# Rotary score products of latent attention on rounded high and low parts

## Chip, cores and metric

One NeuronCore of one Trainium2 chip runs the whole program. The metric is the device time of one execution in microseconds. All tensors are 32-bit floats of ordinary (fp32) or rounded (fp32r) kind.

## What is computed

The program is two transformer blocks of different kinds on a sequence of 1024 tokens. The change lies in the latent attention of the second block, 8 heads with 128 plain and 64 rotary dimensions for queries and keys. The rotary key is one row block shared by all heads; the root of each head's key norm scales it.

```python
q = (rmsnorm_2(c_q, q_norm_g) @ w_uq).reshape(B, S, N_HEADS, QK_DIM)
kv = (rmsnorm_2(c_kv, kv_norm_g) @ w_ukv).reshape(B, S, N_HEADS, QK_NOPE + V_DIM)
...
q = rmsnorm_2(q, qk_q_g)
k = rmsnorm_2(k, qk_k_g)
...
q = jnp.concatenate([q[..., :QK_NOPE], apply_rope(q[..., QK_NOPE:], cos, sin)], axis=-1)
k = jnp.concatenate([k[..., :QK_NOPE], apply_rope(k[..., QK_NOPE:], cos, sin)], axis=-1)
...
for s0 in range(0, S, Q_BLOCK):
    e = s0 + Q_BLOCK
    s = jnp.einsum("bqhd,bkhd->bhqk", q[:, s0:e], k[:, :e]).astype(jnp.float32) * scale
    mask = jnp.arange(e)[None, :] <= (s0 + jnp.arange(Q_BLOCK))[:, None]
    p = jax.nn.softmax(jnp.where(mask, s, -jnp.inf), axis=-1).astype(v.dtype)
    outs.append(jnp.einsum("bhqk,bkhd->bqhd", p, v[:, :e]))
```

## The kernel before

The stage is `latent_attention_stage` (L2309). TensorE, VectorE (DVE), ScalarE (ACT), GpSimd (POOL) and the SP queue each have an instruction stream of their own, written by hand in the order in which it runs, and meet only at semaphores. Dimensions lie on partitions, tokens on columns.

Work runs over 64 pairs of head h and query block b (`every`), 8 blocks of 128 rows a head, block b against (b+1)*128 keys. For a pair TensorE makes the scores (`scores`, L2819): for each piece of up to 512 columns a product of the plain parts (L2832) and one of the rotary parts (L2833) into the same bank, both full precision. VectorE masks the diagonal, takes the maximum and makes the bias (`maximum`, L2505). ScalarE takes the exponential with its sum (`probs`, L2658, its row L2664). VectorE scales by the reciprocal (`normalise`, L2514, row L2519). TensorE transposes (L2844), ScalarE copies the transposes to memory on chip (`copies`, L2674), TensorE multiplies by the values (L2858), and VectorE copies the result to the output tile (`outputs`, L2526). TensorE's stream at a pair holds the scores of the next pair, the transposes of the one before and the value products of the one before that.

Between these stand the preparations of the next head g = h + 1. TensorE projects keys, queries and, for two heads at once, rotary queries, each as three products of rounded high and low parts (`split_matmuls`, L51 to L55), all into one bank `pb`, which is free again when ScalarE has evicted the last result (`take_key`, `take_query`, `take_rotary`). The weights are rounded on ScalarE (`high_weights`, L2599) and their remainder is made on VectorE (`low_weights`, L2446). The logarithms and `rates` turn mean squares into reciprocal roots on ScalarE; `scale_keys` (L2488, L2491) and `query_scales` (L2500, L2501) apply them on VectorE in blocks 6 and 7. The rotation of a pair of heads is a copy of swapped halves by the SP queue (`swap`) and three VectorE instructions: `rotate_cos` (L2475) in block 3, `rotate_sin` (L2478) in block 4, `rotate_sum` (L2482) in block 5 of odd heads.

The rotary product covers 128 partitions: `qrot` holds two heads, 64 rows each, and `k_r` of a head is zero in the other head's rows.

```python
pe.matmul(o, q_g[:, hu, b * P:(b + 1) * P], k_g[:, hu, f * 512:f * 512 + w], start=True, stop=False)
mm = pe.matmul(o, qrot[:, (h // 2) % 2, b * P:(b + 1) * P], k_r[:, hu, f * 512:f * 512 + w], start=False, stop=True)
```

## Time and profile before

| | |
|---|---|
| runs of the kernel | 3359.94, 3370.59, 3400.28 us; median 3370.59 |
| the profiled execution | 3371.98 us, its span 3370.2 us |
| the heads' part of the attention stage | 2104 to 2450 us of the span |
| TensorE busy over the whole span | 3082.5 us (91%) |
| VectorE, ScalarE, GpSimd busy | 1533.2, 991.7, 265.7 us |

A timeline row has the start, the duration, the engine, the line, the operation and its tiles; in brackets the idle time before it and what ended it. Two matmul records (x2) on ordinary floats are one product; records overlap, so what a product takes is read from start to start. The program's `at_` prefix marks the tiles of this stage.

### The profile page before, as it was taken

The page shows a single profiled execution, that of the slowest core. Times are in us where ns is not written, and L with a number is a line of the kernel's source. Part 1 is how long each engine was busy: PE and PEld are TensorE (multiplying, and loading weights), DVE is VectorE, ACT ScalarE, POOL GpSimd, SP SyncE. Part 2 cuts the span into 40 slices and gives each one's busy share as a digit, 9 for nine tenths or more (in the row PEclk, how much of TensorE's full clock was granted, in tenths as well). Part 3 has the DMA queues.
Part 4 walks back from the last instruction along what each step waited for, and adds up shares of the span by engine and source line. Part 5 has one row for each costly group of instructions (what it writes and reads, how often), then busy time and mean ns, then how long its engine had stood idle before and what let it go on. Part 6 is the DMA issues. An engine that isn't in the chain of part 4 may idle for free. (4 is left out here: it accounts for less than half of the span.)

```text
span 3370.2 us, 46585 instructions
## 1 busy us (share of the span) xinstructions
PE 3082.5 (91%) x19662; PEld 2269.8 (67%) x19662; DVE 1533.2 (45%) x2272; ACT 991.7 (29%) x1447; POOL 265.7 (8%) x347
## 2 busy tenths in 40 slices
PE   8999889987999999999999999999889978888776
PEld 6778568886788888887777786666678753333222
DVE  5656345454566336654444454455544342111113
ACT  5333232222223223232333333555532120000000
POOL 0221012121000000000000000000001001111111
PEclk9999699998999999999999999999999988998997
DMA  3332341214333442334322223000164457999998
GB/s 129 119 132 95 130 137 28 78 31 156 101 100 94 132 137 94 95 119 128 122 75 84 79 88 122 18 27 23 38 223 169 163 234 324 423 423 424 423 390 338
DMA packets 140694, 526.06 MB, mean 156 GB/s; under 512 B 19680, under 2 KB 52128, under 8 KB 121416
## 3 DMA queue, kind: packets, MB, share of 16 engines
q1 hardware_dynamic: 102304, 411.06, 33.3%
q0 software_dynamic: 33056, 100.73, 8.0%
q10 hardware_dynamic: 5128, 11.30, 0.9%
q8 instruction: 156, 2.56, 0.3%
q14 instruction: 50, 0.41, 0.0%
HBM read 450.51 MB, written 90.34 MB: 160 GB/s over the span
## 5 line engine op out<-in xcount | busy, mean ns | idle before, releaser
L1388 ACT CAST have_w_hi<-have_w_raw 128x1024 fp32r<-128x1024 f32 (+1 forms) x144 | 147.9, 1027 | 478.5 <-PE ff_acc L55 475.9
L53 PE MATMUL ff_acc<-have_x_hi,have_w_hi 128*128 128x512 f32 x704 | 274.6, 390 | 2.0 <-DVE have_w_lo L1526 2.0
L55 PE MATMUL ff_acc<-have_x_hi,have_w_lo 128*128 128x512 f32 x704 | 274.0, 389 | 0.0
L54 PE MATMUL ff_acc<-have_x_lo,have_w_hi 128*128 128x512 f32 x704 | 273.9, 389 | 0.0
L1526 DVE TENSOR_TENSOR have_w_lo<-have_w_raw,have_w_hi 128x1024 fp32r<-128x1024 f32 (+1 forms) x144 | 171.8, 1193 | 149.5 <-ACT have_w_hi L1388 148.6
L53 PE MATMUL in_acc<-in_x_hi,in_w_hi 128*128 128x512 f32 x432 | 174.9, 405 | 16.8 <-DVE in_x_lo L1210 14.8
L55 PE MATMUL in_acc<-in_x_hi,in_w_lo 128*128 128x512 f32 x432 | 169.4, 392 | 0.0
L54 PE MATMUL in_acc<-in_x_lo,in_w_hi 128*128 128x512 f32 x432 | 169.2, 392 | 0.0
L3601 DVE TENSOR_TENSOR ex_h<-ex_ap,ex_s 128x256 f32<-128x256 f32 x34 | 14.4, 425 | 340.0 <-ACT ex_s L3567 340.0
L53 PE MATMUL ff_acc<-ff_rest,have_w_hi 128*128 128x512 f32 x416 | 164.5, 395 | 0.0
L55 PE MATMUL ff_acc<-ff_rest,have_w_lo 128*128 128x512 f32 x416 | 164.1, 394 | 0.0
L53 PEld LDWEIGHTS ff_acc<-have_x_hi,have_w_hi 128*128 128x128 f32 x704 | 132.2, 188 | 30.0 <-DVE have_w_lo L1526 2.4
L54 PEld LDWEIGHTS ff_acc<-have_x_lo,have_w_hi 128*128 128x128 f32 x704 | 132.2, 188 | 27.6 <-issue 0.2
L55 PEld LDWEIGHTS ff_acc<-have_x_hi,have_w_lo 128*128 128x128 f32 x704 | 132.2, 188 | 27.5
L54 PE MATMUL ff_acc<-have_early,have_w_hi 128*128 128x512 f32 x320 | 126.2, 394 | 0.0
L3525 PE MATMUL ex_ap<-wide_a_hi,ex_xT 128*64 128x512 f32 x384 | 98.1, 669 | 29.7 <-DMA wide_a_hi<-in_w 29.7
L53 PE MATMUL in_acc<-have_x_hi,have_w_hi 128*128 128x512 f32 x296 | 120.2, 406 | 4.7 <-PEq L30 4.7
L3525 PE MATMUL ex_ap<-wide_b_lo,ex_xT 128*64 128x512 f32 x384 | 97.0, 663 | 27.0 <-DMA wide_b_lo<-in_w 25.7
L54 PE MATMUL in_acc<-have_x_lo,have_w_hi 128*128 128x512 f32 x296 | 116.7, 394 | 0.0
L55 PE MATMUL in_acc<-have_x_hi,have_w_lo 128*128 128x512 f32 x296 | 116.5, 393 | 0.0
L53 PE MATMUL in_acc<-have_early,have_w_hi 128*128 128x512 f32 x296 | 115.6, 390 | 0.0
L55 PE MATMUL in_acc<-have_early,have_w_lo 128*128 128x512 f32 x296 | 115.2, 389 | 0.0
(666 smaller groups left out, 6504.7 us busy)
## 6 DMA issues: line engine op xcount, KB each, us to landing
wide_b_lo<-in_w SPq DMA_DIRECT2D x24, 2048.0 KB, 40.0
wide_a_lo<-in_ew SPq DMA_DIRECT2D x48, 1024.0 KB, 38.0
wide_a_hi<-in_w SPq DMA_DIRECT2D x24, 2048.0 KB, 39.6
have_w_raw<-in_w_up SPq DMA_DIRECT2D x88, 512.0 KB, 3.5
wide_b_hi<-in_w SPq DMA_DIRECT2D x20, 2048.0 KB, 36.8
wide_w<-in_ew SPq DMA_DIRECT2D x20, 1024.0 KB, 38.4
have_w_raw<-in_w_in SPq DMA_DIRECT2D x37, 512.0 KB, 3.5
have_w_raw<-in_w_down SPq DMA_DIRECT2D x32, 512.0 KB, 3.6
```

Of the source, the lines that this page charges most:

```text
L53: pe.matmul(out, w_hi, x_hi, start=first, stop=False)
L54: pe.matmul(out, w_hi, x_lo, start=False, stop=False)
L55: return pe.matmul(out, w_lo, x_hi, start=False, stop=last)
L1388: nc.scalar.copy(w_hi[:, j % 3, 0:width], w_raw[:, j % 2, 0:width]).then_inc(w_hi_done, 1)
L1526: tt(w_lo[:, j % 3, 0:width], w_raw[:, j % 2, 0:width], w_hi[:, j % 3, 0:width], ALU.subtract).then_inc(w_lo_done, 1)
L3525: mm = pe.matmul(ap_[u * BS:(u + 1) * BS, :], xT[:, k * P + u * BS:k * P + (u + 1) * BS], wa[2 * g + u][:, k * 512:(k + 1) * 512], start=k ...
L3601: nc.vector.tensor_tensor(h[:, :], ap_[:, FE:2 * FE], s1[:, :], ALU.mult).then_inc(h_ready, 1)
```

## The change

The rotary product of a piece is made from rounded parts, in two products of fp32r operands. `rot_w` holds, for one head, the rounded rotary queries in the head's 64 rows and their remainder in the other 64. The rounded shared key `kr_hi` fills all 128 rows, so one product gives high times high and low times high; `kr_lo`, the key's remainder, is zero in the other half, and the second product gives high times low.

- ScalarE gets `high_rotary` (64x1024, block 5) and `high_shared` (128x512, blocks 6 and 7); `high_weights` moves from block 5 to block 4, ahead of the logarithms.
- VectorE gets `split_rotary` (64x1024, block 6) and `split_shared` (64x512, blocks 6 and 7), which now gives `k_ready`; the product with the shared key covers 128 rows, is written over `k_sq` and waits for the product before it. `rotate_sum` moves to block 4 and `low_weights` to block 5.
- GpSimd's queue copies the remainder of the rotary queries to the other 64 partitions once a head; the first block of a head's scores waits for it.
- The output tile holds two halves of one head instead of two heads, and is stored by halves. `qrot` holds one pair of heads. Places of small tiles change, and two instructions clear `kr_lo` where one cleared `k_r`.
- At the stage's start the rotation moves ahead of the key sums, and the new steps for head 0 stand in the streams as below.

```diff
                 for f in range(b // 4 + 1):
                     w = min(512, (b + 1) * P - f * 512)
                     o = score[:, u, f * 512:f * 512 + w]
                     pe.matmul(o, q_g[:, hu, b * P:(b + 1) * P], k_g[:, hu, f * 512:f * 512 + w], start=True, stop=False)
-                    mm = pe.matmul(o, qrot[:, (h // 2) % 2, b * P:(b + 1) * P], k_r[:, hu, f * 512:f * 512 + w], start=False, stop=True)
+                    pe.matmul(o, rot_w[:, hu, b * P:(b + 1) * P], kr_hi[hu][:, f * 512:f * 512 + w], start=False, stop=False)
+                    mm = pe.matmul(o, rot_w[:, hu, b * P:(b + 1) * P], kr_lo[hu][:, f * 512:f * 512 + w], start=False, stop=True)
...
                 if b == 0:
                     pe.wait_ge(q_evicted, 2 * h + 2)
-                    pe.wait_ge(rotated, h // 2 + 1)
+                    pe.wait_ge(rot_loaded, 16 * (h + 1))
...
+            for g in range(H):
+                rows, at = slice(64 * (g % 2), 64 * (g % 2) + 64), slice(64 - 64 * (g % 2), 128 - 64 * (g % 2))
+                pool.wait_ge(rot_lo_done, g + 1)
+                if g >= 2:
+                    pool.wait_ge(score_ready, NQ * (g - 1))
+                pool.dma_start(rot_w[at, g % 2, :], rot_lo[rows, :]).then_inc(rot_loaded, 16)
...
+            def split_rotary(g):
+                rows = slice(64 * (g % 2), 64 * (g % 2) + 64)
+                dve.wait_ge(rot_hi_done, g + 1)
+                tt(rot_lo[rows, :], qrot[rows, :], rot_w[rows, g % 2, :], ALU.subtract).then_inc(rot_lo_done, 1)
 
             def scale_keys(g, f):
-                u, rows = g % 2, slice(64 * (g % 2), 64 * (g % 2) + 64)
+                u = g % 2
                 dve.wait_ge(roots_ready, 2 * g + 1)
                 dve.wait_ge(k_evicted, 2 * g + 2)
-                st(tt(k_g[:, u, fs(f)], k_g[:, u, fs(f)], k_sq[:, fs(f)], ALU.mult))
-                if g >= 2:
-                    dve.wait_ge(score_ready, NQ * (g - 1))
-                st(tt(k_r[rows, u, fs(f)], krot[rows, fs(f)], k_sq[rows, fs(f)], ALU.mult))
-                st.settle()
-                dve.sem_inc(k_ready, 1)
+                st.link(tt(k_g[:, u, fs(f)], k_g[:, u, fs(f)], k_sq[:, fs(f)], ALU.mult))
+                tt(k_sq[:, fs(f)], krot[:, fs(f)], k_sq[:, fs(f)], ALU.mult).then_inc(shared_ready, 1)
+
+            def split_shared(g, f):
+                u, rows = g % 2, slice(64 * (g % 2), 64 * (g % 2) + 64)
+                dve.wait_ge(kr_hi_done, 2 * g + f + 1)
+                tt(kr_lo[u][rows, fs(f)], k_sq[rows, fs(f)], kr_hi[u][rows, fs(f)], ALU.subtract).then_inc(k_ready, 1)
...
                 if b == 4 and g % 2 == 0:
                     rotate_sin(g // 2)
-                if b == 5:
-                    if g % 2 == 0:
-                        rotate_sum(g // 2)
+                    rotate_sum(g // 2)
+                if b == 5 and g + 1 < H:
+                    low_weights(g + 1)
                 if b == 6:
+                    split_rotary(g)
                     scale_keys(g, 0)
                     query_scales(g)
-                    if g + 1 < H:
-                        low_weights(g + 1)
+                    split_shared(g, 0)
                 if b == 7:
                     scale_keys(g, 1)
+                    split_shared(g, 1)
...
+            def high_rotary(g):
+                rows = slice(64 * (g % 2), 64 * (g % 2) + 64)
+                act.wait_ge(rotated, g // 2 + 1)
+                if g >= 2:
+                    act.wait_ge(score_ready, NQ * (g - 1))
+                nc.scalar.copy(rot_w[rows, g % 2, :], qrot[rows, :]).then_inc(rot_hi_done, 1)
+
+            def high_shared(g, f):
+                act.wait_ge(shared_ready, 2 * g + f + 1)
+                if g >= 2:
+                    act.wait_ge(score_ready, NQ * (g - 1))
+                if g == 0:
+                    act.wait_ge(wv_lo_done, 1)
+                nc.scalar.copy(kr_hi[g % 2][:, fs(f)], k_sq[:, fs(f)]).then_inc(kr_hi_done, 1)
...
+                if b == 4 and g + 1 < H:
+                    high_weights(g + 1)
                 if b == 4 and g < H:
                     logarithms(g)
-                if b == 5 and g + 1 < H:
-                    high_weights(g + 1)
+                if b == 5 and g < H:
+                    high_rotary(g)
+                if b >= 6 and g < H:
+                    high_shared(g, b - 6)
...
             act.wait_ge(key_mean_ready, 1)
             nc.scalar.activation(kv_root, kv_mean, ACT.Sqrt).then_inc(kv_root_ready, 1)
+            high_rotary(0)
             logarithms(0)
             rates(0)
             for j in range(NQ // 2, NQ):
                 evict_values(j)
+            for f in range(2):
+                high_shared(0, f)
             high_weights(1)
```

VectorE in head 3, from the bias of block 6 to the scaling of block 6, before (`at_k_g` and `at_k_r` are the plain and rotary keys of head 4, `at_o_sb` the output tile, `at_pr` the probabilities):

```order
L2512 TENSOR_TENSOR at_bias<-at_mx,at_neg_scale 128x1
L2488 TENSOR_TENSOR at_k_g<-at_k_g,at_k_sq 128x512
L2491 TENSOR_TENSOR at_k_r<-at_krot,at_k_sq 64x512
L2500 TENSOR_SCALAR at_neg_scale<-at_q_inv 128x8
L2501 TENSOR_SCALAR at_q_scale<-at_q_inv 128x8
L2446 TENSOR_TENSOR at_w_lo<-at_w_raw,at_w_hi 128x512
L2526 COPY at_o_sb<-at_ob 128x128
L2518 RECIPROCAL at_rinv<-at_total 128x1
L2519 TENSOR_SCALAR at_pr<-at_pr,at_rinv 128x896
```

The same stretch now (`at_rot_lo` is the remainder of the rotary queries, `at_kr_hi_18039` and `at_kr_lo` the parts of the shared key of even heads):

```order
L2536 TENSOR_TENSOR at_bias<-at_mx,at_neg_scale 128x1
L2505 TENSOR_TENSOR at_rot_lo<-at_qrot,at_rot_w 64x1024
L2511 TENSOR_TENSOR at_k_g<-at_k_g,at_k_sq 128x512
L2512 TENSOR_TENSOR at_k_sq<-at_krot,at_k_sq 128x512
L2524 TENSOR_SCALAR at_neg_scale<-at_q_inv 128x8
L2525 TENSOR_SCALAR at_q_scale<-at_q_inv 128x8
L2517 TENSOR_TENSOR at_kr_lo<-at_k_sq,at_kr_hi_18039 64x512
L2550 COPY at_o_sb<-at_ob 128x128
L2542 RECIPROCAL at_rinv<-at_total 128x1
L2543 TENSOR_SCALAR at_pr<-at_pr,at_rinv 128x896
```

The remainder of the weights went to block 5, and two remainders of the rotary parts stand ahead of the output copy. Block 7 has one more of the second kind.

ScalarE in head 3, from the copy of block 3 to the exponential of block 7, before (`at_w_hi` are the rounded weights):

```order
L2674 COPY at_prT<-at_tr 128x512
L2647 ACT_TABLE_LOAD
L2647 ACTIVATE at_k_sq<-at_k_sq 128x1024
L2649 ACTIVATE at_q_root<-at_q_mean 128x8
L2664 ACT_TABLE_LOAD
L2664 ACTIVATE at_pr,at_total<-at_score,at_bias,at_q_scale 128x768
L2653 ACTIVATE at_k_sq<-at_k_sq 128x1024
L2656 ACTIVATE at_q_inv<-at_q_root 128x8
L2674 COPY at_prT<-at_tr 128x512
L2674 COPY at_prT<-at_tr 128x128
L2599 CAST at_w_hi<-at_w_raw 128x512
L2664 ACTIVATE at_pr,at_total<-at_score,at_bias,at_q_scale 128x896
```

From the copy of block 4 to the exponential of the next head's block 0, now:

```order
L2717 COPY at_prT<-at_tr 128x128
L2672 CAST at_rot_w<-at_qrot 64x1024
L2707 ACTIVATE at_pr,at_total<-at_score,at_bias,at_q_scale 128x896
L2717 COPY at_prT<-at_tr 128x512
L2717 COPY at_prT<-at_tr 128x256
L2680 CAST at_kr_hi_18039<-at_k_sq 128x512
L2656 ACTIVATE at_k_sq<-at_pb 128x512
L2657 ACTIVATE at_k_g<-at_pb,vecs_sb 128x512
L2707 ACTIVATE at_pr,at_total<-at_score,at_bias,at_q_scale 128x1024
L2717 COPY at_prT<-at_tr 128x512
L2717 COPY at_prT<-at_tr 128x384
L2680 CAST at_kr_hi_18039<-at_k_sq 128x512
```

The weight cast has left its place for the block before, the rounding of the rotary queries stands there, and each half of the shared key is rounded behind the copies of blocks 5 and 6.

## Rows read from the trace of the kernel before

**Rows 1.** Busy time by stretch, the eight heads (PE, PEld, DVE, ACT, POOL, clock, DMA, GB/s)

```profile
2104.00:2450.00 346.00, 315.27 (x1637) 226.68 (x1635) 182.21 (x469) 180.38 (x352) 0.00 (x0) 0.99 0.08 27
```

**Rows 2.** Waits of that stretch: us in total, times, longest

```profile
DVE at_o_sb L2526 <- PE at_ob L2858: 105.7, 44, 5.8
ACT at_pr L2664 <- DVE at_bias L2512: 80.4, 45, 3.3
```

**Rows 3.** Timeline of TensorE in head 3: start, us, engine, line, operation

```profile
2262.04 1.02 PE L2832 MATMUL at_score<-at_k_g,at_q_g 128*128 128x512 f32 x2
2262.90 1.02 PE L2833 MATMUL at_score<-at_k_r,at_qrot 128*128 128x512 f32 x2
2263.76 0.38 PE L2832 MATMUL at_score<-at_k_g,at_q_g 128*128 128x128 f32 x2
2263.98 0.39 PE L2833 MATMUL at_score<-at_k_r,at_qrot 128*128 128x128 f32 x2
...
2282.05 0.39 PE L55 MATMUL at_pb<-at_x_hi,at_w_lo 128*128 128x512 f32 x1
2282.28 0.40 PE L53 MATMUL at_pb<-at_x_hi,at_w_hi 128*128 128x512 f32 x1
```

**Rows 4.** Timeline of the end of head 3, all engines

```profile
2275.83 1.13 PE L2832 MATMUL at_score<-at_k_g,at_q_g 128*128 128x512 f32 x2 [0.62 <-ACT at_pr L2664]
...
2277.34 0.63 ACT L2599 CAST at_w_hi<-at_w_raw 128x512 fp32r<-128x512 f32 x1
...
2278.19 1.10 ACT L2664 ACTIVATE at_pr<-at_score,at_bias,at_q_scale 128x896 f32<-128x896 f32 x1 [0.21 <-DVE at_bias L2512]
...
2280.00 0.86 ACT L2674 COPY at_prT<-at_tr 128x512 f32<-128x512 f32 x2 [0.63 <-PE at_tr L2844]
...
2281.14 0.39 PE L2832 MATMUL at_score<-at_k_g,at_q_g 128*128 128x128 f32 x2
2281.34 0.29 DVE L2526 COPY at_o_sb<-at_ob 128x128 f32<-128x128 f32 x1 [0.68 <-PE at_ob L2858]
...
2283.17 0.60 ACT L2627 ACTIVATE at_k_sq<-at_pb 128x512 f32<-128x512 f32 x1 [2.31 <-PE at_pb L55]
...
2285.42 0.98 ACT L2674 COPY at_prT<-at_tr 128x512 f32<-128x512 f32 x2
2285.43 0.29 DVE L2526 COPY at_o_sb<-at_ob 128x128 f32<-128x128 f32 x1
...
2285.83 0.75 DVE L2519 TENSOR_SCALAR at_pr<-at_pr,at_rinv 128x1024 f32<-128x1024 f32 x1
...
2287.32 1.04 PE L2844 MATMUL at_tr<-consts_sb,at_pr 128*128 128x128 f32 x8
```

**Rows 5.** Groups by shape: xcount | busy us, mean ns | idle before and releasers

```profile
L2461 DVE TENSOR_TENSOR at_q_sq<-at_q_sq,at_qr_sq 64x1024 f32<-64x1024 f32 x7 | 8.5, 1220 | 11.8 <-ACT at_q_sq L2618 11.8
L2488 DVE TENSOR_TENSOR at_k_g<-at_k_g,at_k_sq 128x512 f32<-128x512 f32 x14 | 9.7, 692 | 0.0
L2491 DVE TENSOR_TENSOR at_k_r<-at_krot,at_k_sq 64x512 f32<-64x512 f32 x14 | 9.6, 684 | 0.2
L2603 ACT CAST at_wv_hi<-at_wv_raw 128x1024 fp32r<-128x1024 f32 x2 | 2.1, 1071 | 0.0
```

**Rows 6.** DMA issues of GpSimd's queue: a store before the stage, then loads behind it (L3360)

```profile
s_trig<-in_gel POOLq DMA_DIRECT2D x1, 512.0 KB, 2.9
...
DMA to landing us min/median/max: 3.7/5.0/12.3
```

**Rows 7.** Timeline of TensorE at the stage's start

```profile
2102.35 0.59 PE L53 MATMUL at_pb<-at_x_hi,at_w_hi 128*128 128x512 f32 x1 [2.38 <-DVE at_w_lo L2446]
...
2102.74 0.63 PE L54 MATMUL at_pb<-at_x_lo,at_w_hi 128*128 128x512 f32 x1
...
2103.17 0.63 PE L55 MATMUL at_pb<-at_x_hi,at_w_lo 128*128 128x512 f32 x1
```

**Rows 8.** Timeline: TensorE ahead of the first rotary product of head 3

```profile
2244.55 0.50 PE L53 MATMUL at_pb<-at_x_hi,at_w_hi 128*128 128x512 f32 x1 [1.76 <-ACT at_k_g L2628]
```

More of the change, by code:

```diff
@@ L2328, in latent_attention_stage @@
         x_sq = over("x_sq", v_place + 4 * 4 * SEQ, [P, 4, SEQ])
-        q_g, k_g, k_r, qrot = (sb(n, [P, 2, SEQ]) for n in ("q_g", "k_g", "k_r", "qrot"))
-        q_sq, k_sq, qr_sq, qs = (sb(n, [P, SEQ]) for n in ("q_sq", "k_sq", "qr_sq", "qs"))
+        q_g, k_g = (sb(n, [P, 2, SEQ]) for n in ("q_g", "k_g"))
+        rot_w = sb("rot_w", [P, 2, SEQ], F32R)
+        kr_hi = [over("kr_hi0", places["xb"], [P, SEQ], F32R), sb("kr_hi1", [P, SEQ], F32R)]
+        kr_lo = [sb(f"kr_lo{u}", [P, SEQ], F32R) for u in range(2)]
+        q_sq, k_sq, qr_sq, qrot = (sb(n, [P, SEQ]) for n in ("q_sq", "k_sq", "qr_sq", "qrot"))
+        qs_place = next_place(nc)
+        qs = sb("qs", [P, SEQ])
+        rot_lo = over("rot_lo", qs_place, [P, SEQ], F32R)
         cos_q, sin_q, krot, key_mean = (sb(n, [P, SEQ]) for n in ("cos_q", "sin_q", "krot", "key_mean"))
@@ L2336, in latent_attention_stage @@
         o_place = next_place(nc)
-        o_sb = sb("o_sb", [P, 2, SEQ])
-        kpe, kpe_sq = (over(n, o_place + 4 * i * SEQ, [P, SEQ]) for i, n in enumerate(("kpe", "kpe_sq")))
+        o_sb = sb("o_sb", [P, 2, HALF])
+        kpe, kpe_sq = over("kpe", o_place, [P, SEQ]), k_g[:, 1, :]
         q_eps, kv_rms, kv_inv, q_mean, q_root, q_inv = (sb(n, [P, NQ]) for n in ("q_eps", "kv_rms", "kv_inv", "q_mean", "q_root", "q_inv"))
@@ L2359, in latent_attention_stage @@
             sem(n) for n in ("score_ready", "bias_ready", "prob_ready", "norm_ready", "tr_ready", "tr_copied", "ob_ready", "ob_copied"))
+        rot_hi_done, rot_lo_done, rot_loaded, shared_ready, kr_hi_done = (
+            sem(n) for n in ("rot_hi_done", "rot_lo_done", "rot_loaded", "shared_ready", "kr_hi_done"))
         stored = [sem(f"stored{i}") for i in range(2)]
@@ L2423, in _ @@
                 if h:
-                    store(h - 1)
+                    store(h - 1, 1)
+                if h + 1 < H:
+                    store(h, 0)
                 if h == H - 1:
@@ L2428, in _ @@
                         sp.dma_start(raw_at, at).then_inc(ahead_loaded[n], 16)
-            store(H - 1)
-            for u in range(2):
-                sp.wait_ge(stored[u], 16 * H // 2)
+            for f in range(2):
+                store(H - 1, f)
+            for f in range(2):
+                sp.wait_ge(stored[f], 16 * H)
         @block.gpsimd
@@ L2523, in outputs @@
                 dve.wait_ge(ob_ready, n + 1)
-                if b == 0 and h >= 2:
-                    dve.wait_ge(stored[h % 2], 16 * (h // 2))
-                nc.vector.tensor_copy(o_sb[:, h % 2, b * P:(b + 1) * P], ob[:, 0:P]).then_inc(ob_copied, 1)
-            st(nc.vector.memset(k_r[:, :, :], 0.0))
+                if b % 4 == 0 and h:
+                    dve.wait_ge(stored[b // 4], 16 * h)
+                nc.vector.tensor_copy(o_sb[:, b // 4, (b % 4) * P:(b % 4 + 1) * P], ob[:, 0:P]).then_inc(ob_copied, 1)
+            for u in range(2):
+                rows = slice(64 - 64 * u, 128 - 64 * u)
+                st(ts(kr_lo[u][rows, :].rearrange("p (a c) -> p a c", a=DT), ones[rows, :].unsqueeze(1).to_broadcast([64, DT, P]), 0.0, None, ALU.mult))
             low_weights(0)
@@ L2545, in _ @@
             dve.wait_ge(key_mean_ready, 1)
+            rotate_cos(0)
+            rotate_sin(0)
+            rotate_sum(0)
             for f in range(2):
@@ L2549, in _ @@
             query_mean(0)
[L2550 to L2552 removed]
+            split_rotary(0)
             dve.wait_ge(kv_root_ready, 1)
@@ L2704, in _ @@
                 evict_values(j)
+            for f in range(2):
+                high_shared(0, f)
             high_weights(1)
```

52 lines of the change are left out of this document (25 added, 27 removed).

## The prediction

> **What bounds the kernel now.** I read first the busy time by stretch for the eight attention heads, which is the only stage touched [rows 1]: TensorE is busy 315.27 of 346 us, VectorE 182.21, ScalarE 180.38, GpSimd nothing. TensorE looks like the bound, and the reader should see at once that only 30.7 us of it are idle. Then the waits of the stage [rows 2]: VectorE waits 105.7 us for the value products and ScalarE 80.4 us for VectorE's bias. Both engines have time to spare on average, and none on average says where. So I read the timeline of one head's end last, row by row [rows 4], because all engines run their instructions in program order: an instruction that waits holds up everything behind it.
>
> I write block b for the b-th 128 query rows of a head (b = 0 to 7, block b has (b+1)*128 columns), s(b) for its score products on TensorE, prob(b) for its exponential on ScalarE (L2664), norm(b) for its scaling on VectorE (L2519).
>
> **What the change takes from TensorE.** A full-precision product of 512 columns takes from 2262.04 to 2262.90, 0.86 us, one of 128 columns from 2263.76 to 2263.98, 0.22 [rows 3]: in proportion to the width, so 0.65 and 0.43 for 384 and 256. A product of rounded values with 512 columns takes 0.23 (2282.05 to 2282.28) [rows 3]. The rotary product becomes two rounded ones: 0.46 for 512 columns, a gain of 0.40. No row shows a narrower rounded product; its cost lies between 0.23 scaled by width and the 0.23 of a full one. I take the scaled value, with a floor of 0.11 (half of the 0.22 that two records of 128 columns take): gains of 0.30, 0.19 and 0 for 384, 256 and 128 columns. A head has 6, 2, 2 and 2 pieces of these widths: 6*0.40 + 2*0.30 + 2*0.19 = 3.4 us, for eight heads 27 us. At the other end, 0.23 for every width, narrow pieces lose and the gain is 6*0.40 + 2*0.19 - 2*0.03 - 2*0.24 = 2.2 us a head, 18 us in all.
>
> **What it adds beside TensorE.** Per head: a rounding copy of 64x1024 on ScalarE, which I price at the 1.07 of the 128x1024 cast; two rounding copies of 128x512, 0.63 each as the cast of that width; on VectorE a 64x1024 difference, 1.22, and two 64x512 differences, 0.68 each [rows 4, 5]. That is 2.3 and 2.6 us a head. By the averages of rows 1 it would be hidden. By order it is not, since the steps form a ladder between two engines, and the products wait at its foot. The shared-key product (L2491) now covers 128 rows in place of 64 at the same price: 64x512 takes 0.68 and 128x512 takes 0.69 on VectorE [rows 5].
>
> **The walk through one head's end** (head 3, clock of the profiled execution [rows 4]; new times are mine).
> 1. ScalarE's path from prob(4) over the logarithms to prob(5) has no gap before, and s(7) on TensorE waits 0.62 for it, until 2275.83. The weight cast (0.63) now stands ahead of the logarithms; s(4) is 0.40 shorter. Net +0.3: s(7) starts at 2276.1 and ends 0.8 earlier than it did relative to its start. Up to here TensorE has gained nothing, its savings of s(5) and s(6) lengthened this wait.
> 2. The cast's old place (2277.34) is taken by the 1.07 of the rotary rounding: prob(6) moves from 2278.19 to 2278.7. VectorE's rotary difference waits for the rounding and runs 2278.75 to 2279.97.
> 3. Behind it stand the two products of keys, 0.69 each and 0.15 for the wait now between them, to 2281.5; ScalarE's copy of the result to 2282.2; VectorE's difference of it to 2283.0. It stands ahead of the output copy, which before ran at 2281.34: norm(6) and all behind it on VectorE are 1.7 late.
> 4. s(0) of head 4 needs this difference (2283.0) and the rotary rows that GpSimd's queue copies to the other 64 partitions. The nearest landing of a GpSimd copy is 2.9 us from issue [rows 6], so also 2283.0. s(0) moves from 2281.14 to 2283.05, +1.9, with nothing of the 0.8 left. The key product behind it, ScalarE's eviction of it (2283.17 before) and prob(7) move by the same 1.9.
> 5. Then the ladder is climbed a second time. ScalarE's copies of block 6 (2285.42) now end at 2288.3; the rounding of the second key half ends 2288.95, its difference on VectorE 2289.7, and only then comes the output copy that was at 2285.43. norm(7) is 4.3 late. TensorE needed it at 2287.32 with 0.74 in hand (norm(7) ended at 2286.58, 1.15 after the output copy began), so transposes of block 7 move by 3.6; s(2) gives back 0.3. **Sum: +3.3 us** for this head.
>
> Where the next head begins with a rotary product, TensorE waited for ScalarE's eviction already, 1.76 us [rows 8]. There s(1) and s(2) only lengthen that wait. The same walk with the wider cast ahead of the logarithms gives norm(7) 4.1 late and the whole of it counts: **+4.1 us**. There are three such beginnings (heads 1, 3, 5) and four of the other kind: 3*4.1 + 4*3.3 = 25.5. Bounds for one head: if both ladders are absorbed, the gain of 3.4; if GpSimd's copy lands late, 2.1 more (below).
>
> **Start and end of the stage.** Moving the three rotations ahead of the sums fills idle VectorE time. But ScalarE gets the rotary rounding (1.07) ahead of the logarithms and two key roundings (2*0.6) ahead of the weight cast, whose result frees the key product that TensorE starts at 2102.35 [rows 7]. +2.2 us; between 0, if the earlier rotations pay for it, and 3.6, were the differences on VectorE to add to it. The first clearing of the unused rows happens before weights arrive and costs nothing; without that cover two such writes cost 2*1.2. Head 7 prepares no head after it: s(5) to s(7) gain 0.59 + 0.70 + 0.80 = 2.1, between 0 and 3.4.
> The store of each head's output in halves, the smaller buffers and the weight slots change no wait that TensorE meets: the queue's commands stand 20 us and more ahead of their use. If that cover were gone, a landing of 2.9 us a head would be the price.
>
> **Sum.** 25.5 + 2.2 - 2.1 = +25.6 on the profiled execution's 3371.98 us (its span is 3370.2, 1.8 lie around it), which stands 1.4 above the median of the runs, 3370.59. I forecast 3397.6. About 2% is what a measurement of this kernel can tell from no change, 67 us; neither the gain of 27 nor the loss of 26 reaches it.
>
> **Rivals.**
> *The products' gain arrives.* For it: TensorE is the busiest engine by far [rows 1], and VectorE waits 105.7 us for it [rows 2]. If the ladder fits in those waits, 3371.98 - 27 = 3345. Against it: VectorE's waits lie in blocks 0 to 3, the ladder in blocks 6 and 7, where VectorE waited only 0.68 and ScalarE 0.63 [rows 4].
> *Half of the ladder is absorbed.* If ScalarE reaches the second key rounding while TensorE still has blocks 5 and 6 to turn, only the first rung counts: s(0) +1.9, less 0.2 of s(1) and 0.3 of s(2): 1.4 a head, 9.8 for seven, with start and end 3382.
> *GpSimd's copy lands late.* Place: the wait of s(0) of each head for the copied rows. The other copies that GpSimd starts from memory land in 3.7 to 12.3 us, 5.0 in the middle [rows 6]. It decides from 3.0 us on, since the key difference is ready then. At 5.0 the seven heads pay 7*2.1 = 14.7 more: 3412, slower.
> The Trainium skill has a rule for this (SBUF — State Buffer, Who interferes with whom): descriptors of a copy from GpSimd's queue are written by GpSimd, and VectorE locks it out of the shared port while it runs in a two-port mode. Here norm(b) would be such an instruction, and it stands just behind the ladder; no run so far shows such a copy during one. By that rule the late landing is the likelier, and the sum would be 3412.
> *The clock.* After the 2.38 us wait of the start the rounded products of 512 columns began 0.43 apart (2102.74, 2103.17) instead of 0.23 [rows 7]: the lower of TensorE's two levels. The new waits of 2 us a head are as long. It is left inside the range: at 1.2 us for six such products and a head, seven heads cost 8.
>
> **How the numbers follow.** Forecast 50%, half absorbed 15%, full gain 17%, late copy 18%. The range for 8 in 10 cannot take in both 3345 and 3412 with their spread; I leave out the full gain in most of its width and go from 3353 to 3416. The likeliest case alone, with rounded products at their dearer price (+9) and the start's bounds, is 3388 to 3410. Chances: faster by over 2% needs 67 us off a stage that has at most 27 to give, 0.01; slower by over 2% needs landings of some 10 us in each head together with the lower clock, 0.03; within 2%, 0.96.
>
> **What would show it.** Right: TensorE busy time in the heads falls by some 25 us and its idle time rises by more; s(0) of each head waits about 2 us for VectorE or the copy; the transposes of block 7 wait for norm(7); head periods grow by 3 to 4 us. The forecast is wrong if those waits are under 1 us each, if the copy lands after 4 us, or if rounded products of 128 columns take 0.23 or more.

## The result, and the profile after

The changed kernel takes 3399.51 us (median of 20 runs, 3390.93 to 3433.32), the kernel before 3369.19 us in 20 runs beside them. The ratio is 1.0093, with a 95% interval of 1.0069 to 1.0117: 30 us slower, a loss that is real and under 2%. The profiled execution takes 3405.77 us, its span is 3404.1 us against 3370.2.

A whole run is a blunt ruler for a stage of 340 us: among the executions read below, the stages ahead of the heads differ by 10 us and more. So I measure the heads by themselves, from the first bias that VectorE writes to the 64th, and call this **the stretch**. First the two ends of it before, in VectorE's timeline:

```profile
2106.62 0.16 DVE L2512 TENSOR_TENSOR at_bias<-at_mx,at_neg_scale 128x1 f32<-128x1 f32 x1
...
2440.76 0.16 DVE L2512 TENSOR_TENSOR at_bias<-at_mx,at_neg_scale 128x1 f32<-128x1 f32 x1
```

And after:

```profile
2107.23 0.16 DVE L2536 TENSOR_TENSOR at_bias<-at_mx,at_neg_scale 128x1 f32<-128x1 f32 x1
...
2474.99 0.16 DVE L2536 TENSOR_TENSOR at_bias<-at_mx,at_neg_scale 128x1 f32<-128x1 f32 x1
```

The stretch grew from 334.1 to 367.8 us, +33.6 of the span's +33.9. It begins 0.6 us later, and what lies behind it is 929.4 us before and 929.1 now. In all kernels that follow, this rest is 925 to 930 us.

The stretch is read from one execution of each kernel, and it has a scatter of its own. Where an edit doesn't reach, the distances between the biases mostly repeat to 0.1 us or better. The exceptions are blocks in which the granted clock fell in one execution and not in the other. The last head is the same in the kernel before and in that of experiment 10. From its bias of block 3 to that of block 7 it takes 21.84 us in the one, with a granted clock of 0.89 and 0.82 in blocks 4 and 5, and 19.54 in the other, where the clock stayed at 1.00. So 2.3 us of the 334.1 are a fall of the clock that the program doesn't force. Differences of the stretch under some 4 us decide nothing by themselves, unless the blocks in which they arise say what they are.

Busy time of the heads after, the row that answers to [rows 1] (same columns, a window 25 us longer):

```profile
2104.00:2475.00 371.00, 304.87 (x1595) 237.28 (x1594) 198.00 (x486) 191.29 (x367) 3.57 (x7) 0.94 0.10 30
```

TensorE is busy 304.87 us where it was 315.27, but its idle time rose from 30.7 to 66.1 us, and the granted clock of the stage fell from 0.99 to 0.94. The fall of the busy time, 10.4 us, is smaller than what the products save, in part since products at a lower clock take longer. VectorE and ScalarE have 16 and 11 us more. The waits of the same window (engine, tile and line waited for: us in total, times, longest) answer to [rows 2]:

```profile
ACT at_pr L2707 <- DVE at_bias L2536: 89.6, 40, 3.7
DVE at_o_sb L2550 <- PE at_ob L2909: 89.5, 32, 8.6
...
DVE at_kr_lo L2517 <- ACT at_kr_hi L2680: 20.4, 14, 3.1
...
PE at_score L2882 <- ACT at_pr L2707: 15.9, 11, 2.0
...
PE at_pb L53 <- ACT at_k_g L2657: 15.2, 5, 4.1
...
PE at_score L2882 <- DMA at_rot_w<-at_rot_lo: 14.0, 6, 2.7
```

TensorE's own waits before, in the heads:

```profile
PE at_pb L53 <- ACT at_k_g L2628: 7.6, 6, 1.8
PE at_score L2832 <- ACT at_pr L2664: 7.1, 10, 2.2
```

The 20.4 us in which VectorE waits for a rounded key half are new, and so are TensorE's 14.0 us for the copied rotary rows. Its waits for the key eviction and for the exponential doubled, 14.7 to 31.1 us. The end of head 3 shows them in order; it answers to [rows 4]:

```profile
2297.74 1.12 PE L2882 MATMUL at_score<-at_k_g,at_q_g 128*128 128x512 f32 x2 [1.83 <-ACT at_pr L2707]
...
2299.26 1.05 ACT L2672 CAST at_rot_w<-at_qrot 64x1024 fp32r<-64x1024 f32 x1
...
2300.20 1.10 ACT L2707 ACTIVATE at_pr<-at_score,at_bias,at_q_scale 128x896 f32<-128x896 f32 x1
...
2300.34 1.22 DVE L2505 TENSOR_TENSOR at_rot_lo<-at_qrot,at_rot_w 64x1024 fp32r<-64x1024 f32 x1 [0.28 <-ACT at_rot_w L2672]
...
2302.92 0.62 ACT L2680 CAST at_kr_hi<-at_k_sq 128x512 fp32r<-128x512 f32 x1 [0.79 <-DVE at_k_sq L2512]
2303.57 0.68 DVE L2517 TENSOR_TENSOR at_kr_lo<-at_k_sq,at_kr_hi 64x512 fp32r<-64x512 f32 x1 [0.53 <-ACT at_kr_hi L2680]
...
2304.94 0.46 PE L2882 MATMUL at_score<-at_k_g,at_q_g 128*128 128x128 f32 x2 [2.51 <-DMA at_rot_w<-at_rot_lo]
...
2308.10 1.21 ACT L2707 ACTIVATE at_pr<-at_score,at_bias,at_q_scale 128x1024 f32<-128x1024 f32 x1
...
2310.11 0.66 ACT L2680 CAST at_kr_hi<-at_k_sq 128x512 fp32r<-128x512 f32 x1
...
2310.80 0.68 DVE L2517 TENSOR_TENSOR at_kr_lo<-at_k_sq,at_kr_hi 64x512 fp32r<-64x512 f32 x1 [2.56 <-ACT at_kr_hi L2680]
...
2311.79 0.76 DVE L2543 TENSOR_SCALAR at_pr<-at_pr,at_rinv 128x1024 f32<-128x1024 f32 x1
...
2312.60 1.09 PE L2895 MATMUL at_tr<-consts_sb,at_pr 128*128 128x128 f32 x8 [1.45 <-DVE at_pr L2543]
```

Read it as two climbs. From 2299.26 to 2304.25 the work goes ScalarE, VectorE, ScalarE, VectorE, and TensorE stands still from 2302.4. From 2310.11 to 2311.5 it goes ScalarE, VectorE once more, and only then may VectorE scale block 7.

What the products cost, in TensorE's timeline, one piece of 512 and one of 384 columns (answers to [rows 3]):

```profile
2291.88 1.12 PE L2882 MATMUL at_score<-at_k_g,at_q_g 128*128 128x512 f32 x2 [0.50 <-ACT at_pr L2707]
2292.45 0.79 PE L2883 MATMUL at_score<-at_kr_hi,at_rot_w 128*128 128x512 f32 x1
2293.08 0.40 PE L2884 MATMUL at_score<-at_kr_lo,at_rot_w 128*128 128x512 f32 x1
2293.31 0.81 PE L2882 MATMUL at_score<-at_k_g,at_q_g 128*128 128x384 f32 x2
2293.66 0.63 PE L2883 MATMUL at_score<-at_kr_hi,at_rot_w 128*128 128x384 f32 x1
2294.13 0.34 PE L2884 MATMUL at_score<-at_kr_lo,at_rot_w 128*128 128x384 f32 x1
2294.30 0.49 PE L2895 MATMUL at_tr<-consts_sb,at_pr 128*128 128x128 f32 x3
```

The second rounded product takes 0.23 and 0.17 us. Where the first begins inside the full-precision one can't be read off, since a record's start is modelled there; the whole piece of 384 takes 0.99, where two full-precision products took 1.29.

### The profile page after: what moved, and what is told of

It reads as the page before. It is cut to its first block and busy times, and to the rows that moved or that the text cites. A ratio compares the mean times of both kernels' runs of the same rounds, so it can differ in the third digit from the quotient of the medians.

```text
span 3404.1 us, 46666 instructions
## 1 busy us (share of the span) xinstructions
PE 3078.8 (90%) x19662; PEld 2288.0 (67%) x19662; DVE 1553.0 (46%) x2297; ACT 1007.9 (30%) x1471; POOL 269.6 (8%) x355
## 5 line engine op out<-in xcount | busy, mean ns | idle before, releaser
L3576 PE MATMUL ex_ap<-wide_b_lo,ex_xT 128*64 128x512 f32 x384 | 97.0, 663 | 26.9 <-DMA wide_b_lo<-in_w 25.5
```

Source lines behind the costliest of these rows:

```text
L3576: mm = pe.matmul(ap_[u * BS:(u + 1) * BS, :], xT[:, k * P + u * BS:k * P + (u + 1) * BS], wa[2 * g + u][:, k * 512:(k + 1) * 512], start=k ...
```

## Experiments

Diffs are against the changed kernel unless another is named. Times of the runs beside each other; the kernel before took 3365.01, 3366.76, 3365.10 and 3365.98 us in the four sets (1 to 4, 5 to 8, 9 to 11, 12). The ratios are the estimates on record for each set, and can differ by 0.001 from the quotient of two medians.

**1. The products put back.**

```diff
-pe.matmul(o, rot_w[...], kr_hi[...], start=False, stop=False)
-mm = pe.matmul(o, rot_w[...], kr_lo[...], start=False, stop=True)
+mm = pe.matmul(o, rot_w[...].bitcast(F32), kr_hi[...].bitcast(F32), start=False, stop=True)
```

> Edit: the two rounded rotary products are put back into one full-precision product (rounded high keys only; the low part of the keys is left out), all roundings, differences, copies and waits stay. Ladder theory (the dearer preparation at a head's end costs, the cheaper products give back 3.4 us per head and all of it reaches the end because TensorE is the slower engine in the middle of a head): slower than the changed kernel by 18 to 27 us, 3417 to 3427 us, with the 512-column pieces 0.86 us apart again. Rival (the cheaper products never reached the end, the middle of a head is bound by ScalarE and VectorE): within 5 us of the changed kernel, 3395 to 3405 us.

Measured: 3404.54 us (4 runs), 1.0108 of before (1.0055 to 1.0160); stretch 374.3 us, 6.5 more than the changed kernel's 367.8. The ladder theory's 18 to 27 us missed. The time lies in the rival's 3395 to 3405, the stretch 1.5 us above the rival's 5. The rounded products take 27 us off TensorE and give back 6.5. TensorE's waits for the exponential are 8.3 us here and 15.9 in the changed kernel: part of what it saves turns into waiting. So the new steps cost 40.2 us of stretch (374.3 - 334.1), the products return 6.5. My first expectation also contradicted the prediction, whose walk had found no gain of TensorE in blocks 5 and 6.

**2. The second rung.** The difference of the second key half moves behind the maximum of the next block:

```diff
                 maximum(h, b)
+                if b == 0 and h:
+                    split_shared(h, 1)
...
                 if b == 7:
                     scale_keys(g, 1)
-                    split_shared(g, 1)
```

> Edit: the difference of the second half of the shared key (split_shared(g, 1)) moves from the end of a head's block 7 to behind the row maximum of the next head's block 0; nothing else. Ladder theory (scaling of block 7 is 4.2 us late because VectorE stands in front of it waiting for ScalarE's rounded half): scaling of block 7 starts about 2.2 us earlier against the exponential of block 7, TensorE's wait of 4.1 us for the key eviction in heads 1, 3 and 5 shrinks to about 2 us, 1.5 to 3 us back per head over 7 heads: 3380 to 3388 us. Rival (first scores of the next head are held by GpSimd's copy, which is untouched, and all follows from them): within 4 us of the changed kernel, 3395 to 3403 us.

Measured: 3385.91 us, 1.0058 (1.0034 to 1.0082); stretch 351.3, 16.5 us less, 13.1 of them between the last bias of a head and the first of the next. The ladder theory holds and the rival falls. The exponential and the scaling of block 7 in this kernel's timeline:

```profile
2303.00 1.21 ACT L2708 ACTIVATE at_pr<-at_score,at_bias,at_q_scale 128x1024 f32<-128x1024 f32 x1
...
2305.11 0.75 DVE L2543 TENSOR_SCALAR at_pr<-at_pr,at_rinv 128x1024 f32<-128x1024 f32 x1
```

2.11 us lie between their starts in place of 3.69 (2308.10 to 2311.79 above): 1.6 us earlier, where I expected 2.2. TensorE's waits for the key eviction fell from 15.2 to 8.2 us, the longest from 4.1 to 2.0.

**3. Without GpSimd's copy**, which stays for heads 0 and 1 only (the queue's swap, which waited for the copy, waits for the difference instead):

```diff
-            for g in range(H):
+            for g in range(2):
...
-                    pe.wait_ge(rot_loaded, 16 * (h + 1))
+                    pe.wait_ge(rot_loaded, 16 * min(h + 1, 2))
+                    pe.wait_ge(rot_lo_done, h + 1)
```

> Edit: GpSimd's copy of the low queries is made for heads 0 and 1 only and left out for heads 2 to 7, whose first scores wait for the difference itself; the low part of their queries is left out of the result by it. Ladder theory (behind the copy the key difference of the first half is ready only 0.7 us before the copy lands, and VectorE's row maximum of the new head waits for the scaling of block 7 anyway): 0 to 0.7 us per head, 3394 to 3400 us. Rival (the landing of 2.9 us is what delays the next head): the first scores go 2.5 us earlier in each of 6 heads, 3384 to 3388 us.

Measured: 3395.62 us, 1.0081 (1.0049 to 1.0113); stretch 364.1, 3.7 less, where the rival had 2.5 us in each of six heads. The distances from the last bias of a head to the first of the next say it more firmly than the sum: in heads 2 to 6 they are 0.3 to 1.1 us shorter, 3.4 in all, as the ladder theory has it. In the waits of this kernel another releaser stands where the copy stood, with nearly the same sum:

```profile
PE at_score L2883 <- DVE at_kr_lo L2517: 13.1, 7, 2.2
```

In the changed kernel the copy is named because it ends last by 0.7 us, not because it costs 14.0 us. A wait's releaser tells what came last, not what removing it would bring.

**4. The wait filled.** Where TensorE waits 4.1 us at the start of heads 1, 3 and 5 it runs products whose result is overwritten (`fill(n, 26)`: 26 rounded products of 256 columns):

```diff
+                if h % 2 and b == 0 and g < H:
+                    fill(n, 26)
                 if b == 0 and g < H and g % 2 == 0:
                     rotary(g // 2, 0)
```

> Edit: 26 rounded products of 256 columns into a bank that the next transposes overwrite, run by TensorE where it waits 4.1 us for the key eviction at the start of heads 1, 3 and 5; nothing of the computation changes. At 0.12 us each they fill 3.1 us. Clock theory (the granted clock falls to its lower level behind these waits, and the projection products behind are 0.43 us apart in place of 0.23): the wait shrinks below 1 us, the products behind it are 0.23 us apart, and each of the three heads is 1.5 to 3 us shorter: 3391 to 3395 us. Rival (the clock costs nothing there, since ScalarE and VectorE are late anyway): within 1 us of the changed kernel, or later by up to 3 us if the filling itself delays TensorE.

Measured: 3396.07 us, 1.0085 (1.0057 to 1.0113); stretch 362.6, 5.2 less. The time misses the expected 3391 to 3395 and doesn't tell the kernel from the changed one. TensorE at the start of head 3 in the changed kernel:

```profile
2263.56 0.79 PE L53 MATMUL at_pb<-at_x_hi,at_w_hi 128*128 128x512 f32 x1 [4.06 <-ACT at_k_g L2657]
2264.15 0.63 PE L54 MATMUL at_pb<-at_x_lo,at_w_hi 128*128 128x512 f32 x1
2264.58 0.63 PE L55 MATMUL at_pb<-at_x_hi,at_w_lo 128*128 128x512 f32 x1
```

And with the filling:

```profile
2259.25 3.27 PE L2917 MATMUL at_tr<-at_w_hi 128*128 128x256 f32 x26
2263.48 0.50 PE L53 MATMUL at_pb<-at_x_hi,at_w_hi 128*128 128x512 f32 x1 [0.95 <-ACT at_k_g L2657]
2263.81 0.39 PE L54 MATMUL at_pb<-at_x_lo,at_w_hi 128*128 128x512 f32 x1
2264.04 0.40 PE L55 MATMUL at_pb<-at_x_hi,at_w_lo 128*128 128x512 f32 x1
```

The release comes at the same moment in both (2263.56, 2263.48), but products behind the idle wait are 0.43 us apart, those behind the filled one 0.23: the lower and the higher of the two clock levels. What that is worth stands between the biases of blocks 0 and 1 of head 3. In the changed kernel:

```profile
2261.70 0.16 DVE L2536 TENSOR_TENSOR at_bias<-at_mx,at_neg_scale 128x1 f32<-128x1 f32 x1
...
2271.85 0.16 DVE L2536 TENSOR_TENSOR at_bias<-at_mx,at_neg_scale 128x1 f32<-128x1 f32 x1
```

And with the filling:

```profile
2261.62 0.16 DVE L2536 TENSOR_TENSOR at_bias<-at_mx,at_neg_scale 128x1 f32<-128x1 f32 x1
...
2268.98 0.16 DVE L2536 TENSOR_TENSOR at_bias<-at_mx,at_neg_scale 128x1 f32<-128x1 f32 x1
```

10.15 us became 7.36, and 7.38 is what the kernel before takes there. The same distance in every head, in us:

| head | 0 | 1 | 2 | 3 | 4 | 5 | 6 | 7 |
|---|---|---|---|---|---|---|---|---|
| before | 3.06 | 7.37 | 7.37 | 7.38 | 4.20 | 7.38 | 4.19 | 3.56 |
| changed | 4.86 | 8.97 | 9.01 | 10.15 | 3.57 | 8.98 | 3.56 | 5.19 |
| filled in heads 1, 3, 5 | 4.85 | 7.39 | 9.84 | 7.36 | 3.57 | 7.38 | 3.57 | 3.57 |

In the three filled heads the granted clock of this piece rose from 0.81, 0.66 and 0.81 to 1.00, and the excess over the kernel before is gone to within 0.02 us: 6.0 us in all. Heads 0, 2 and 7 of the changed kernel have an excess of the same kind, at a clock of 0.50, 0.81 and 0.72. Where the clock stayed at 1.00, the same pieces took 3.02 and 7.57 (experiment 7) and 3.57 us (here). Together the six have 11.0 us that the lower clock costs, 9.2 of them in heads 1 to 7. The prediction had left this out of its sum. (Elsewhere the two executions differ by the scatter: head 2 took 2.0 us more with the filling, head 7 took 1.6 less in this piece.)

**5. Key product first.** TensorE had ready work queued behind the wait for the first scores:

```diff
+                if b == 7 and g + 1 < H:
+                    key(g + 1, 0)
                 if n + 1 < len(every):
                     scores(*every[n + 1])
...
-                if b == 7 and g + 1 < H:
-                    key(g + 1, 0)
```

> Edit: in block 7 TensorE runs the first key product of the head after next ahead of the first scores of the next head; the second rung stays as in the changed kernel. Ladder theory (TensorE waits 2.5 us for the copied rotary rows with 1.4 us of ready key products queued behind): the wait shrinks to about 1.1 us, ScalarE evicts the key 1.4 us or more earlier and reaches the exponential of block 7 at once, 1 to 2 us per head over 6 heads, 6 to 12 us: the stretch from the first to the last bias 356 to 362 us in place of 367.8, the time 3388 to 3394 us. Rival (the second rung on VectorE ends last whatever TensorE does): within 3 us of the changed kernel, 3396 to 3402 us.

Measured: 3393.18 us, 1.0070 (1.0046 to 1.0095); stretch 362.8, 5.0 less, just short of what I expected; the time is within it. TensorE's waits for the scaling of block 7 rose from 4.9 to 9.0 us: the second rung took over part of the gain.

**6. Both together** (the edits of 2 and 5).

> Edit: key product first together with the second rung behind block 0's maximum. If the two delays are in series (first the wait for the copy, then the second rung), the gains add: 16.5 us of the second rung and 6 to 12 us of the other, stretch 339 to 345 us, time 3374 to 3380 us. Rival (one hides the other): stretch 348 us or more, time 3383 us or more. With either it stays slower than the kernel before by the first rung.

Measured: 3376.09 us, 1.0045 (1.0013 to 1.0077); stretch 340.7, both as expected for delays in series. The key product is worth 10.6 us once the second rung is out of the way, against 5.0 with it.

**7. Rotary split early for odd heads**, on top of 6:

```diff
-                if b == 5 and g < H:
+                if b == (3 if g % 2 else 5) and g < H:
                     high_rotary(g)
...
+                if b == (4 if g % 2 else 6):
+                    split_rotary(g)
                 if b == 6:
-                    split_rotary(g)
                     scale_keys(g, 0)
```

> Edit: as the one before, and for odd heads (whose rotary rows are ready a head earlier) the rounding stands in block 3, the difference in block 4, in place of blocks 5 and 6; even heads as they were. Ladder theory (the first rung costs ScalarE 1.05 and VectorE 1.22 us in series in blocks 5 and 6): in the four heads 0, 2, 4 and 6 the first scores wait for the key difference alone, about 2 us earlier, 1 to 2 us a head back: 4 to 8 us less than the one before, stretch 333 to 340 us, time 3368 to 3376 us. Rival (the copy and the rotary difference are covered once key products stand ahead): within 2 us of the one before.

Measured: 3369.58 us, 1.0013 (0.9987 to 1.0039); stretch 334.0, another 6.7 less, as expected. Of these, 1.8 lie in head 0 ahead of the edit's first instruction: block 1 took 3.02 us at a granted clock of 1.00, in experiment 6 it took 4.86. That leaves 4.9 for the edit. With the same operations as the changed kernel, in another order, the loss of the stretch is gone but for some 4 us: 334.0 has this 1.8 in its favour, and the 334.1 before has the 2.3 of its last head against it.

**8. The weight cast earlier**, on top of 7:

```diff
-                if b == 4 and g + 1 < H:
+                if b == 3 and g + 1 < H:
                     high_weights(g + 1)
...
-                if b == 5 and g + 1 < H:
+                if b == (4 if g % 2 else 5) and g + 1 < H:
                     low_weights(g + 1)
```

> Edit: as the one before, and the cast of the next weights goes from block 4 to block 3 on ScalarE (its difference to block 4 on VectorE ahead of odd heads). Step 1 of the walk (the cast ahead of the logarithms delays the scores of block 7 by 0.3 us in one kind of head and by its wider form's 1.07 us in the other, since TensorE waits there for the exponential of block 5): 0.3 to 1 us per head, 2 to 7 us less, stretch 328 to 336 us, time 3363 to 3372 us, level with or below the kernel before. Rival (the cast only moves the same work to a block whose copies then come late): no gain or up to 3 us lost.

Measured: 3368.30 us, 0.9999 (0.9979 to 1.0020); stretch 334.3 against 334.0. By the sums the rival would be right, but they don't decide it. TensorE's waits for the exponential fell from 16.3 to 13.1 us. From block 3 to block 3, heads 3 to 4, 4 to 5 and 5 to 6 are shorter by 0.5 us each. Against that, block 1 of heads 0, 2 and 3 took 4.86, 9.20 and 9.42 us in place of 3.02, 7.57 and 7.82, at a granted clock of 0.50, 0.81 and 0.82 where it had been 1.00; head 0's block 1 lies ahead of the edit. Whether step 1 of the walk is worth its 0.3 us a head stays open.

**9. Turned work first.** On top of 7, transposes of block 7 and values of block 6 go ahead of the first rotary product in heads 1, 3 and 5:

```diff
+                ahead = b == 0 and n and g < H and g % 2 == 0
+                if ahead:
+                    transposes(*every[n - 1])
+                    values(*every[n - 2])
                 if b == 0 and g < H and g % 2 == 0:
                     rotary(g // 2, 0)
```

> Edit: as g3_rotary_early, and where heads 1, 3 and 5 begin, TensorE runs the transposes of block 7 and the value products of block 6 ahead of the first rotary product, for which it waits 2.4 us. Order theory (any wait of TensorE with ready work queued behind it is lost, and the lower clock behind it doubles the loss): 2 to 3 us in each of three heads, stretch 325 to 329 us in place of 334.0, time 3359 to 3366 us, below the kernel before (some 3366 here). Rival (the rotary product is the late thing and pushes the scores of block 2 as before): within 2 us of g3_rotary_early, 3368 to 3373 us.

Measured: 3371.21 us, 1.0014 (0.9979 to 1.0049); stretch 330.7, 3.3 less. Heads 1, 3 and 5, each from the last bias of the head ahead to its own, give 1.8, 1.8 and 3.2 us, as the order theory has it. Heads 0 and 2, which the edit doesn't touch, lost 1.7 and 1.6 in this execution, in their block 1 at a granted clock of 0.50 and 0.81. So the stretch lies between the two expectations. The time is in the rival's 3368 to 3373, not in the 3359 to 3366 that I had hoped for.

**10. The same order in the kernel before.**

> Edit: the same order of TensorE's instructions at the beginning of heads 1, 3 and 5, in the kernel before the change, where the wait was 1.8 us; nothing else. It is the control: what the order alone brings without rounded products. Order theory: 1 to 2 us in each of three heads, stretch 328 to 331 us in place of 334.1, time 3 to 6 us below the kernel before. Rival (before, TensorE had the work to hide it): within 2 us of the kernel before.

Measured: 3365.97 us, 0.9994 (0.9968 to 1.0021); stretch 328.3, 5.8 less than 334.1. Heads 1, 3 and 5 give 1.3 us each, as the order theory has it; 2.3 us are the clock in the last head, which the order doesn't touch. The time, expected 3 to 6 us below the kernel before, shows nothing of it. The control matters: the best order of the changed kernel, 330.7, is not below the old arithmetic in the like order. No version that was run is measurably faster than the kernel before.

**11. Full-precision product in the mended order** (9 with the edit of 1).

> Edit: as h1_turn_first, with one full-precision rotary product in place of the two rounded ones (the low part of the keys is left out of the result), as in e1_fp32_pass. If the waits at the heads' ends had hidden the products' gain, it shows now that most of them are gone: 12 to 20 us slower than h1_turn_first. Rival (TensorE waits in blocks 5 and 7 for ScalarE's exponential behind the logarithms, whatever the products cost): 4 to 9 us slower, as the 6.5 us that the stretch of e1_fp32_pass was longer than that of the changed kernel.

Measured: 3370.79 us, 1.0000 (0.9969 to 1.0032); stretch 335.7, 5.0 more than 330.7, within the rival's 4 to 9. (Block 1 of head 2 took 9.17 us in experiment 9 and 7.57 here, by the clock; without that it would be nearer to 7.) So with the ladder mostly gone the rounded products still bring only 5 to 7 of their 27 us. It wasn't the ladder that hid them. In the last head, from the bias of block 3 to that of block 7, they bring 1.9 us (18.54 to 16.62), in experiment 1 likewise 1.6.

**12. Cheaper products without a ladder**, in the kernel before:

```diff
-mm = pe.matmul(o, qrot[...], k_r[...], start=False, stop=True)
+mm = pe.matmul(o, qrot[...].bitcast(F32R), k_r[...].bitcast(F32R), start=False, stop=True)
```

VectorE's last rotary addition and its key product write rounded values, as do ScalarE's eviction and the rotary product with the cosine; the clearing of the unused rows does so too, in a form that goes with it.

> Edit, in the kernel before the change: the rotary product becomes one rounded product of keys and queries that VectorE writes rounded in the first place (the low parts of both are left out of the result); no splitting, no copy, no new wait. It takes 0.63, 0.48, 0.31 and 0.11 us from a piece of 512, 384, 256 and 128 columns, 5.6 us per head, 45 us of TensorE's busy time in all. If TensorE, busy 91 % of these heads, bounds them: stretch 289 to 305 us in place of 334.1. If it waits for ScalarE's exponentials whenever its products get shorter, as the 6.5 and 5.0 us of e1 and h3 out of 27 say: a fifth to a third of it, 9 to 15 us, stretch 319 to 325 us, the last head alone 4 to 6 us of it, and TensorE's wait for the exponential (7.1 us before) up to 20 us or more.

Measured: 3363.37 us (11 runs), 0.9995 (0.9972 to 1.0018); stretch 319.2, 14.9 less than before, 5.1 of it in the last head, of which 2.3 are the clock of the kernel before. That leaves 12.6 for the edit. TensorE's waits for the exponential, 7.1 us before, in the window that ends at 2440:

```profile
PE at_score L2833 <- ACT at_pr L2665: 19.6, 15, 2.6
```

45 us taken off an engine that was busy 91% of these heads shortened them by some 13, in the bounds that I had expected if TensorE waits for ScalarE whenever its products get shorter, and far from the 29 to 45 if it bounds the heads. The medians show only 2.6 us, and by the interval at most 9.4; the stretch is read from one execution each. That gap stays open.

## Why the prediction came out, and where it did not

The number held: 3397.6 forecast, 3399.51 measured. That it held to 2 us is in part luck. Against the profiled execution the forecast was +25.6 us and the span grew by 33.9, so the sum was 8.3 short; the median grew by 30.3.

What the prediction had right is the mechanism at the heads' ends. What it had too small is the clock behind the new waits, and two smaller terms went the other way.

**The walk**, laid over the rows above with the bias of block 3 of head 3 as common point (2262.71 before, 2284.50 after, so 21.79 is taken off):
- s(7) began 0.12 late; forecast 0.3. Right in kind: TensorE gained nothing up to there. Experiment 8 leaves the size of the term open.
- s(0) began 2.01 late (2304.94 against [rows 4]); forecast 1.9. The key difference ended at 2304.25 and the copy landed 0.7 later; the forecast had both at one time.
- norm(7) 4.17 late; forecast 4.3. Transposes of block 7 3.49 late; forecast 3.6.
- The bias of block 3 of head 4 3.24 late; forecast for this head's end 3.3.

That both rungs count, and in series, is shown by experiments 2, 6 and 7: 16.5 us for the second rung over seven heads, some 5 for a rotary split off the first, 10.6 for work put into the wait between them.

**The products.** 27 us stands as TensorE's own saving by the distances between products: a pair of 384 columns went from 1.29 to 0.99 us, a rounded product of 128 took the floor of 0.11. (By busy time experiments 9 and 11 differ by 19.6 us only, 292.24 to 311.79 over their own stretches; records overlap and their ends are modelled, so I go by the distances.) That it does not reach the end was also forecast for blocks 5 and 6, and experiments 1 and 11 put a size on it, 5 to 7 us. As a sign I had named a busy time some 25 us lower; it fell by 10.4, in part since the lower clock lengthened other products. The last head climbs no ladder at its end. From its bias of block 3 to that of block 7 it takes 16.64 us where it took 21.84, 5.2 less against the 2.1 forecast and above the bound of 3.4. Of these, 2.3 are the clock of the kernel before, and experiments 1 and 11 give the products 1.6 and 1.9. The term itself was well sized; the excess helped the number by luck.

**The start.** The key product waits 3.29 us in place of 2.38 [rows 7]. Measured from the value products of the stage it begins 1.9 late (2091.67 to 2102.89, before 2092.98 to 2102.35); forecast 2.2. In the span only 0.6 us of it arrive, because the stage ahead ended 1.3 earlier in this execution. That is luck as well.

**What failed: the clock's place in the sum.** The prediction named it and left it inside the range, at 8 us; its sum has it at nothing. Taken from the bias of block 3 of a head to that of the next, so that one head's end lies between, the kernel grew by this much:

| end of head | 0 | 1 | 2 | 3 | 4 | 5 | 6 |
|---|---|---|---|---|---|---|---|
| forecast | 4.1 | 3.3 | 4.1 | 3.3 | 4.1 | 3.3 | 3.3 |
| measured | 6.2 | 6.1 | 7.4 | 3.2 | 6.3 | 3.8 | 4.3 |
| of it the lower clock in block 1 | 1.6 | 1.6 | 2.8 | - | 1.6 | - | 1.6 |

25.5 us were forecast and 37.3 measured. The last row is the excess of the table in experiment 4, 9.2 us in all, and without it 28.1 remain. Experiment 4 takes 6.0 of the 9.2 away by filling three waits. So the clock was a term of the likeliest case, not its margin. Head 0 lost another 1.8 us in its block 1 behind the wait of the start, which no term covered. The 8.3 us that the sum was short add up so: 9.2 for the clock, 2.6 for the rest of the ends, 1.5 for head 0 up to block 3, less 3.1 in the last head, 1.6 at the start and 0.3 behind the heads.

**What failed besides: the sorting of the heads.** I took the end of head 1 with those that cost 3.3 us. Without the clock it cost 4.5, as the ends of heads 0, 2 and 4 did. The next head begins with value products that wait for the same bank, 2.47 us for the key eviction, and behaves like the rotary kind. I had sorted by the name of the product, not by the bank it needs. The argument against the full gain also misread a row: ScalarE waited not only 0.63 us but also 2.31 there, for the key product [rows 4]. The ladder still didn't fit in.

**The rivals.** The full gain (3345) is refuted by the result; experiments 1 and 12 show why. Half absorbed (3382) is refuted by experiment 2: the second rung counts whole. The late copy, which had to land later than 3.0 us after its issue, is refuted by the copy's own entry, eight copies, with the least, median and longest time to landing:

```profile
L2455 POOL DMA_DIRECT2D at_rot_w<-at_rot_lo x8: 509/509/530, 2093.5 to 2436.8; - x8
...
DMA to landing us min/median/max: 2.8/2.9/3.0
```

The rule of the Trainium skill (SBUF — State Buffer, Who interferes with whom) was not put to the test as I had drawn it. GpSimd issues the copy at 2301.85, while VectorE runs the key products; the scaling that might lock it out begins at 2304.56, when the copy is nearly through. Experiments 7, 8 and 9 come nearer: in heads 2, 4 and 6 a scaling of 128x640 (0.55 us) begins 0.26 us after the copy's issue does, while the issue takes 0.51. These nine copies landed after 2.8 to 3.1 us, so a scaling over the second half of the issue cost at most 0.3. Experiment 11, where the scaling begins just behind the issue, has 3.1 as well. No run here shows a copy whose issue begins during a scaling.

Open stays what bounds blocks 1 to 6 row by row: the runs show that part of TensorE's saving there turns into waits for ScalarE's exponential (7.1 to 19.6 us in experiment 12), and no run made ScalarE's part shorter.

## What to carry to other kernels

An engine that is busy 91% of a stage need not bound it: ask at each of its waits what comes last, and test with the work simply taken out, before paying other engines to make it cheaper. Splitting a value in two halves puts a ladder (round here, subtract there) between in-order engines; place each rung a block before its use, and leave nothing ready queued behind a wait. Price a new wait of TensorE as its length plus the products behind it at the lower clock. And before a difference of one execution is read as the work of an edit, look in which blocks it arises and at the granted clock there.

## What was unexpected of the hardware

- A wait of 4 us cost more than its length: products ran 0.43 apart behind it, 0.23 behind a filled one, with the release at the same moment (experiment 4), and the block behind took 1.6 to 2.8 us longer. Even the mended order has a granted clock of 0.98 in the heads where the old arithmetic has 0.99 to 1.00.
- A copy of 64x1024 values between partitions by GpSimd's queue landed in 2.8 to 3.0 us in all eight cases, beside a busy VectorE, and in at most 3.2 in every run here.
- Rounded products narrower than 512 columns cost by their width, 0.17 us for 384, and 26 of 256 columns took 3.27 us, 0.126 each.
